# A decoder layer's products with their 576 token columns cut into 512 and 64 instead of 288 and 288

## The chip, the cores and the metric

One core of one Trainium2 chip runs the whole program. The metric is the device time of one execution, in microseconds (us). PE is TensorE (PEld its weight loads), DVE is VectorE, ACT is ScalarE, POOL is GpSimd, SP the engine that issues most DMAs.

## What is computed

One inference step of one decoder layer on 512 prompt tokens and 64 sample tokens (8 sequences of 8), 576 token columns in all. Two branches run on the normed input: a Conformer convolution and a sparse attention whose indexer picks keys by a top-k. They are merged, and a gated feed-forward network with a short convolution follows. Cut to what the products touch:

```
h  = rmsnorm(x) * (1 + sc1) + sh1
z  = h @ w_in                       # 2048 x 4688: za, zg, q, k, v, indexer q and k
a  = za * sigmoid(zg)               # then a depthwise convolution of width 31
o  = concat(conv(a), sparse_attention(q, k, v, indexer)) @ w_out     # 2048 x 2048
x1 = x + gt1 * o
u  = (rmsnorm(x1) * (1 + sc2) + sh2) @ w_up                          # 2048 x 11264
y  = x1 + gt2 * (silu(conv3(u_gate)) * conv3(u_val)) @ w_down        # 5632 x 2048
```

sc, sh and gt (shift, scale, gate) come from a conditioning vector by another product, w_ada.

## The kernel before

Activations lie transposed, channels on the 128 partitions and the 576 tokens in the columns: columns 0 to 511 (SEQ) the prompt, 512 to 575 (NS = 64) the samples. Each product is made in three passes of float32r, high weights by high operand, high by low, low by high. SP fetches a chunk of raw weights (128 x 1024), ACT rounds it to whi (L668), POOL subtracts to get wlo (L604), each with two buffers, and PE multiplies. A chunk's buffers come free when PE has used it.

`unit` (L907 to L923) is the inner loop of all these products. For each weight tile of 128 x 128 and each of the three passes it issues two matmuls with the same weights, one for each half of the columns (TH = 288), into two neighbouring PSUM banks: L919 is the one matmul line. Each matmul instruction brings its own weight load. A product (`gemm`) is two units of 48 matmuls: 96 matmuls, 48 pairs. A down step (`down`) is four parts of 12 matmuls for four output rows.

The order of stages:
- indexer: nine products (the last with 80 output channels), each followed by a rotation on PE
- eight convolution turns of two products. The DVE does the convolution, 31 taps, and top-k work of the indexer between. ACT and PE also make a part of the w_ada product in each turn. `mix` exists once for each engine; ACT takes the sigmoid of the first product (L740), DVE reads the second at L1616 to L1618.
- q/k/v: twelve products, with DVE work for norms, rotation and top-k between
- attention, which the change doesn't touch
- output: sixteen products, `residual` (L1811) on DVE after each
- feed-forward: 22 groups. A group has four products with w_up (quarters q = 0 to 3); `up_out` (L1855) reads each from PSUM. From group 1 on a quarter also has a down step for the group before, whose four parts go to DVE's `residual` one by one. PE starts part nn only when the residual of part nn - 2 is done (s_dy). The groups run two a turn in a loop of ten turns.

`residual` makes the samples' part first (L1817), then the prompt's part, in two instructions because the prompt lies in two banks: 288 columns (L1818) and 224 (L1819), and last an add of 64 columns (L1821).

Helpers: `bank(n)` is a PSUM bank of 512 float32, `pair(n)` the first 288 columns of two banks, `halves` cuts 576 columns in two. Other PE work (norm sums, rotations) keeps `pair`.

Of the kernel before, what the change touches and what calls it, by code (L numbers as in the profile page):

```python
# [9 lines left out]
ACT = mybir.ActivationFunctionType  # L10
ALU = mybir.AluOpType
# [3 lines left out]
D, SEQ, DB, DS = 2048, 512, 8, 8  # L15
NS = DB * DS
T = SEQ + NS
TH = T // 2
# [19 lines left out]
NG, GT = 22, 2  # L38
# [130 lines left out]
def layer_program(nc, x_prompt, x_sample, cache_k, cache_v, cache_kidx, state_conv, state_ffn, page_table,  # L169
# [3 lines left out]
    V, A, G = nc.vector, nc.scalar, nc.gpsimd  # L173
    mm, tr = nc.tensor.matmul, nc.tensor.transpose

    ctx = ExitStack()
    with ctx:
# [30 lines left out]
        tmp = sb("tmp", [128, 2, T])  # L208
# [3 lines left out]
        yS = sb("yS", [128, NS])  # L212
# [13 lines left out]
        XH = at(0, "XH", [128, KT, T], F32R)  # L226
        XL = at(XB, "XL", [128, KT, T], F32R)
# [28 lines left out]
        hist = at(o, "hist", [128, CW - 1 + SEQ])  # L256
# [36 lines left out]
        def bank(n, rows=128, c0=0, c1=512):  # L293
            return ps_all[0:rows, n, c0:c1]

        def pair(n, rows=128):

            return ps_all[0:rows, n:n + 2, 0:TH]

        def k_slot(n):  # L300

# [2 lines left out]
        def halves(ap):  # L304
            return ap.rearrange("p (a b) -> p a b", a=2)
# [328 lines left out]
        def _(act):  # L634
# [99 lines left out]
            def mix(i):  # L734
                u = Tally(U_MIX, i, 12)
                first = isinstance(i, int)
                hi(u, 0, 4)
                act.wait_ge(s_used, u.index(1) + 3)
                w(act, s_a, i)
                A.activation(halves(sg[:, :]), pair(0), ACT.Sigmoid).then_inc(s_sg, 1)  # L740
                if not first:
                    root_var(i - 1)
                ada_rows(i + 8, i + 8)
                act.wait_ge(s_at, i + 1)
                w(act, s_ao, 32 * i)
                A.activation(cvs[0:NS, 0, :], bank(5, NS, 64, 192), ACT.Copy)
                A.activation(cvs[0:30, 1, :], bank(5, 30, 192, 320), ACT.Copy).then_inc(s_ae, 1)
                if not first:
                    silu_conv(i - 1)
# [152 lines left out]
        def _(pe):  # L902
            pe.sem_inc(s_used, 2)

            def unit(u, m, dst, k0, first, last, width=128, kts=8, nn=0, stride=None, opH=None, opL=None, inc=True,
                     operand_from=None):

                stride = stride or width
                s = u.slot(m, 2)
                for k in range(kts):  # L910
                    if operand_from is not None:
                        pe.wait_ge(s_X, operand_from + k0 + k + 1)
                    a = k * stride + nn * 128
                    h, l = whi[:, s, a:a + width], wlo[:, s, a:a + width]
                    for wt, x in ((h, opH), (h, opL), (l, opH)):
                        for t in range(2):
                            st = first and k == 0 and wt is h and x is opH
                            sp_ = last and k == kts - 1 and wt is l
                            ins = mm(dst[:, t, :], wt, x(k0 + k, t), start=st, stop=sp_)  # L919
                if inc:  # L920
                    ins.then_inc(s_used, 1)
                return ins

            XHt = lambda k, t: XH[:, k, t * TH:t * TH + TH]
            XLt = lambda k, t: XL[:, k, t * TH:t * TH + TH]

            def gemm(u, k, slot, rows_=128, operand_from=None):

                for m in range(2):
                    pe.wait_ge(s_lo, u.index(k + m) + 1)  # L930
                    unit(u, k + m, pair(2 * slot, rows_), m * 8, m == 0, m == 1, width=rows_, opH=XHt, opL=XLt,
                         operand_from=operand_from)

            def ada(u, k, nth, halfway=None):
# [428 lines left out]
            def down(u, k, g, par, m, tail=False):  # L1363


                gh = lambda kk, t: gH[:, par, kk, t * TH:t * TH + TH]
                gl = lambda kk, t: gL[:, par, kk, t * TH:t * TH + TH]
                pe.wait_ge(s_lo, u.index(k) + 1)
                for nn in range(4):
                    n = 4 * m + nn  # L1370
                    if nn == 0 and not tail:
                        pe.wait_ge(s_uv, 4 * (g + 1) + m)
                    else:
                        pe.wait_ge(s_dy, 16 * g + (n + 1))
                    ins = unit(u, k, pair(6 if nn % 2 else 2 * (1 - m % 2)), 0, True, True, width=128, kts=GT, nn=nn,
                               stride=512, opH=gh, opL=gl, inc=(nn == 3))
                    if nn < 3:
                        ins.then_inc(s_dq, 1)
# [45 lines left out]
        def _(dve):  # L1424
# [77 lines left out]
            def evac(unit_done, slot, rows_=128):  # L1502

                dve.wait_ge(s_used, unit_done + 3)
                V.tensor_copy(halves(tmp[0:rows_, slot, :]), pair(2 * slot, rows_)).then_inc(s_tmp, 1)
            dve.wait_ge(s_tab, 16)
            evac(Tally(U_IDX).index(1), 0)
            evac(Tally(U_IDX).index(3), 1)
# [99 lines left out]
            def mix(i):  # L1608
                first = isinstance(i, int)
                u = Tally(U_MIX, i, 12)  # L1610
                dve.wait_ge(s_stt, i + 1)
                V.tensor_copy(hs[:, :, 0:CW - 1], bank(5, 128, 0, 240).rearrange("p (b r) -> p b r", b=DB)).then_inc(s_ste, 1)
                dve.wait_ge(s_used, u.index(3) + 3)
                dve.wait_ge(s_sg, i + 1)
                w(dve, s_at, i)
                TT(hist[:, 30:30 + TH], bank(2, 128, 0, TH), sg[:, 0:TH], ALU.mult)  # L1616
                TT(hist[:, 30 + TH:], bank(3, 128, 0, SEQ - TH), sg[:, TH:SEQ], ALU.mult)
                link(TT(yS[:, :], bank(3, 128, SEQ - TH, TH), sg[:, SEQ:T], ALU.mult))  # L1618
                V.tensor_copy(hs[:, :, CW - 1:], by8(yS[:, :])).then_inc(s_a, 1)
                dve.wait_ge(s_a, i + 1)  # L1620
                if not first:
                    norm_group(i - 1)
                bias = vT[:, 0, bass.ds(i + B_DWA, 1)]
                pa, sa = yb[:, 0:SEQ], by8(yb[:, SEQ:T])
                TS(sa, hs[:, :, 0:DS], w_tap(i, 0), bias, ALU.mult, ALU.add)
                link(TS(pa, hist[:, 0:SEQ], w_tap(i, 0), bias, ALU.mult, ALU.add))
                for k in range(1, CW):

                    if k == 7 and not first:
                        norm_group_end(i - 1)  # L1630
                    link.hold(STT(sa, hs[:, :, k:k + DS], w_tap(i, k), sa, ALU.mult, ALU.add))  # L1631
                    last = STT(pa, hist[:, k:k + SEQ], w_tap(i, k), pa, ALU.mult, ALU.add)  # L1632
                    if k < CW - 1:
                        link(last)
                    else:
                        last.then_inc(s_y, 1)
                take_prompt()
# [172 lines left out]

            def residual(n, slot, gate, done, s_out):  # L1811

                a, b_ = bank(2 * slot, 128, 0, TH), bank(2 * slot + 1, 128, 0, SEQ - TH)
                gp = adaT[:, bass.ds(n + gate, 1), 0:1].rearrange("p a c -> p (a c)")
                gs = adaT[:, bass.ds(n + gate, 1), 1:NC].rearrange("p a c -> p (a c)").unsqueeze(2).to_broadcast([128, DB, DS])
                row = xT[:, bass.ds(n, 1), :].rearrange("p a t -> p (a t)")
                link.hold(TT(by8(yS[:, :]), by8(bank(2 * slot + 1, 128, SEQ - TH, TH)), gs, ALU.mult))  # L1817
                STT(row[:, 0:TH], a, gp, row[:, 0:TH], ALU.mult, ALU.add)  # L1818
                STT(row[:, TH:SEQ], b_, gp, row[:, TH:SEQ], ALU.mult, ALU.add)  # L1819
                link.catch()  # L1820
                TT(row[:, SEQ:T], row[:, SEQ:T], yS[:, :], ALU.add).then_inc(s_out, 1)  # L1821
                dve.wait_ge(s_out, done)
# [32 lines left out]
            def up_out(done, g, j, v):  # L1855

                q = 2 * j + v
                dve.wait_ge(s_used, done + 3)
                w(dve, s_fot, 2 * g + j)
                V.tensor_copy(up[:, v, 2:2 + TH], bank(2 * v, 128, 0, TH))  # L1860
                V.tensor_copy(up[:, v, 2 + TH:], bank(2 * v + 1, 128, 0, SEQ - TH))
                V.tensor_copy(us[:, v, :, 0:2], sF[:, q, :].rearrange("p (b r) -> p b r", r=2))
                s_ = by8(bank(2 * v + 1, 128, SEQ - TH, TH))
                V.tensor_copy(uS[:, v, :].rearrange("p (b r) -> p b r", r=2), s_[:, :, DS - 2:])
                V.tensor_copy(us[:, v, :, 2:], s_).then_inc(s_uv, 1)
                dve.wait_ge(s_uv, 4 * g + q + 1)
# [80 lines left out]
```

## Time and profile before

| | us |
|---|---|
| three runs | 3624.88, 3629.68, 3630.54 |
| median | 3629.68 |
| span of the profiled execution | 3632.8 |
| PE busy in it | 3187.5 (88%) |
| PE weight loads busy | 2789.9 (77%) |
| DVE busy | 2054.5 (57%) |
| POOL busy | 1002.3 (28%) |
| ACT busy | 755.7 (21%) |

The profile shows one execution. The span reaches from its first to its last instruction. Matmul durations overlap: a matmul of 288 columns is shown with some 0.30 us, while the next starts 0.13 us after it; so the distances between starts are read here, not the durations. A granted clock of 1.00 is 2.4 GHz, 0.50 is 1.2 GHz.

### The profile page before, as it was taken

The page shows a single profiled execution, that of the slowest core. Times are in us where ns is not written, and L with a number is a line of the kernel's source. Part 1 is how long each engine was busy: PE and PEld are TensorE (multiplying, and loading weights), DVE is VectorE, ACT ScalarE, POOL GpSimd, SP SyncE. Part 2 cuts the span into 40 slices and gives each one's busy share as a digit, 9 for nine tenths or more (in the row PEclk, how much of TensorE's full clock was granted, in tenths as well). Part 3 has the DMA queues.
Part 4 walks back from the last instruction along what each step waited for, and adds up shares of the span by engine and source line. Part 5 has one row for each costly group of instructions (what it writes and reads, how often), then busy time and mean ns, then how long its engine had stood idle before and what let it go on. Part 6 is the DMA issues. An engine that isn't in the chain of part 4 may idle for free.

```text
span 3632.8 us, 59213 instructions
## 1 busy us (share of the span) xinstructions
PE 3187.5 (88%) x21620; PEld 2789.9 (77%) x21623; DVE 2054.5 (57%) x4192; ACT 755.7 (21%) x1192; POOL 1002.3 (28%) x584
## 2 busy tenths in 40 slices
PE   6698877776887777799799999999999999999996
PEld 3294466655873444699799999999999999999996
DVE  2425179999878844300655655555655556555564
ACT  2212222222112212211221211111112112121121
POOL 0031321221230013133233333333333333333331
PEclk9896989888997877899799999999999999999998
DMA  7720244342227455422122222222222222222221
GB/s 235 247 69 21 71 141 130 95 134 78 74 79 255 134 146 156 118 75 75 48 81 76 81 77 77 77 77 77 78 79 80 77 74 80 75 79 77 78 82 65
DMA packets 419657, 356.83 MB, mean 98 GB/s; under 512 B 28785, under 2 KB 338613, under 8 KB 418229
## 3 DMA queue, kind: packets, MB, share of 16 engines
q1 hardware_dynamic: 408626, 327.85, 30.2%
q0 software_dynamic: 8704, 19.27, 1.9%
q10 hardware_dynamic: 2075, 6.34, 0.6%
q8 instruction: 159, 2.61, 0.3%
q14 instruction: 93, 0.75, 0.1%
HBM read 346.15 MB, written 7.96 MB: 97 GB/s over the span
## 4 chain that ended last, share of the span: by engine, by line
PE 66%; DVE 18%; issue 12%; DMA 1%; ACT 1%; POOL 0%; DVEq 0%; SPq 0%; POOLq 0%; ACTq 0%
PE ps L919 56%; DVE yb L1632 5%; DVE xT L1821 2%; PE ps L1053 1%; DVE xT L1819 1%; PE ps L1280 1%; DVE sq L1603 1%; PE ps L1267 1%; DMA raw<-in_w_ada 1%; DVE scD L1731 1%; PE ps L1385 1%; DVE mx L1729 1%; PE ps L1085 1%; DVE yb L1631 1%; PE ps L947 1%
## 5 line engine op out<-in xcount | busy, mean ns | idle before, releaser
L604 POOL TENSOR_TENSOR wlo<-raw,whi 128x1024 fp32r<-128x1024 f32 x370 | 889.4, 2405 | 1931.1 <-ACT whi L668 1931.1
L919 PE MATMUL ps<-XH,whi 128*128 128x288 f32 (+1 forms) x4512 | 997.3, 302 | 82.3 <-POOL wlo L604 64.4
L919 PE MATMUL ps<-XL,whi 128*128 128x288 f32 (+1 forms) x4512 | 979.2, 299 | 0.0
L919 PE MATMUL ps<-XH,wlo 128*128 128x288 f32 (+1 forms) x4512 | 977.5, 298 | 0.0
L919 PEld LDWEIGHTS ps<-XH,whi 128*128 128x128 f32 (+1 forms) x4512 | 739.8, 192 | 95.4 <-POOL wlo L604 61.4
L919 PEld LDWEIGHTS ps<-XL,whi 128*128 128x128 f32 (+1 forms) x4512 | 740.2, 192 | 0.0
L919 PEld LDWEIGHTS ps<-XH,wlo 128*128 128x128 f32 (+1 forms) x4512 | 738.0, 191 | 0.0
L668 ACT ACTIVATE whi<-raw 128x1024 fp32r<-128x1024 f32 x370 | 389.2, 1055 | 1501.0 <-PE ps L919 1474.7
L919 PE MATMUL ps<-gH,whi 128*128 128x288 f32 x1408 | 310.9, 302 | 53.4 <-DVE xT L1821 45.4
L1860 DVE COPY up<-ps 128x288 f32<-128x288 f32 x88 | 40.3, 458 | 532.9 <-PE ps L919 527.0
L919 PE MATMUL ps<-gL,whi 128*128 128x288 f32 x1408 | 300.4, 294 | 0.0
L919 PE MATMUL ps<-gH,wlo 128*128 128x288 f32 x1408 | 300.3, 294 | 0.0
L1817 DVE TENSOR_TENSOR yS<-ps,adaT 128x64 f32<-128x64 f32 x368 | 82.9, 225 | 363.3 <-PE ps L919 353.1
L919 PEld LDWEIGHTS ps<-gH,whi 128*128 128x128 f32 x1408 | 223.9, 188 | 74.0 <-DVE xT L1821 65.7
L947 PE MATMUL ps<-raw,csT 128*32 128x512 f32 x768 | 179.7, 695 | 62.6 <-DMA raw<-in_w_ada 52.5
L919 PEld LDWEIGHTS ps<-gL,whi 128*128 128x128 f32 x1408 | 226.3, 188 | 0.0
L919 PEld LDWEIGHTS ps<-gH,wlo 128*128 128x128 f32 x1408 | 225.7, 188 | 0.0
L1844 DVE TENSOR_SCALAR tmp<-up,vT 128x512 f32<-128x512 f32 x88 | 197.3, 2242 | 42.7 <-issue 28.3
L1632 DVE SCALAR_TENSOR_TENSOR yb<-hist,vT,yb 128x512 f32<-128x512 f32 x240 | 196.0, 817 | 0.0
L1818 DVE SCALAR_TENSOR_TENSOR xT<-ps,adaT,xT 128x288 f32<-128x288 f32 (+1 forms) x368 | 187.1, 508 | 0.0
L1819 DVE SCALAR_TENSOR_TENSOR xT<-ps,adaT,xT 128x224 f32<-128x224 f32 (+1 forms) x368 | 162.7, 442 | 0.0
L390 POOL DMA_DIRECT2D Vp<-in_cache_v x128 | 68.7, 537 | 330.9 <-issue 330.9
(277 smaller groups left out, 2876.8 us busy)
## 6 DMA issues: line engine op xcount, KB each, us to landing
raw<-in_w_ada SPq DMA_DIRECT2D x192, 512.0 KB, 4.6
raw<-in_w_up SPq DMA_DIRECT2D x176, 512.0 KB, 4.1
raw<-in_w_down SPq DMA_DIRECT2D x88, 512.0 KB, 3.6
raw<-in_w_in SPq DMA_DIRECT2D x72, 512.0 KB, 5.5
Vp<-in_cache_v POOLq DMA_DIRECT2D x128, 128.0 KB, 3.0
raw<-in_w_out SPq DMA_DIRECT2D x32, 512.0 KB, 3.9
Kp<-in_cache_k SPq DMA_DIRECT2D x64, 128.0 KB, 2.7
KpB<-in_cache_k SPq DMA_DIRECT2D x64, 128.0 KB, 2.9
```

The costliest lines, as they stand in the source:

```text
L390: eng.dma_start(dst(k), cache[0, bass.ds(pg, 1)].rearrange("a s g d -> s (a g d)" if len(cache.shape) == 5 else "a s d -> s (a d)")).then_ ...
L604: G.tensor_tensor(wlo[:, u.slot(m, 2), 0:width], raw[:, u.slot(m, 4), 0:width], whi[:, u.slot(m, 2), 0:width].bitcast(F32), ALU.subtract). ...
L668: A.activation(whi[:, u.slot(m, 2), 0:width], raw[:, u.slot(m, 4), 0:width], ACT.Copy)\
L919: ins = mm(dst[:, t, :], wt, x(k0 + k, t), start=st, stop=sp_)
L947: ins = mm(ps_all[g:g + 32, bk, :], csT[:, kt, :], raw[:, s, kt % 2 * 512:kt % 2 * 512 + 512], start=kt < 4, stop=kt >= KT - 4)
L1632: last = STT(pa, hist[:, k:k + SEQ], w_tap(i, k), pa, ALU.mult, ALU.add)
L1817: link.hold(TT(by8(yS[:, :]), by8(bank(2 * slot + 1, 128, SEQ - TH, TH)), gs, ALU.mult))
L1818: STT(row[:, 0:TH], a, gp, row[:, 0:TH], ALU.mult, ALU.add)
L1819: STT(row[:, TH:SEQ], b_, gp, row[:, TH:SEQ], ALU.mult, ALU.add)
L1821: TT(row[:, SEQ:T], row[:, SEQ:T], yS[:, :], ALU.add).then_inc(s_out, 1)
L1844: link.hold(TS(pa, up[:, v, 0:SEQ], tap(0), bias, ALU.mult, ALU.add))
L1860: V.tensor_copy(up[:, v, 2:2 + TH], bank(2 * v, 128, 0, TH))
```

## The change

Everywhere that `unit` writes a product, the columns are cut at 512: the first matmul of a pair takes the 512 prompt columns into one bank, the second the 64 sample columns into the next bank. The number of matmuls, weight loads and columns stays. What reads a product from PSUM follows: where the prompt lay in two banks it lies in one, so two DVE instructions become one (L1616/L1617, L1818/L1819, L1860/L1861), and where one instruction read both halves at once (the sigmoid L740 and the evacuation copy L1505) there are now two.

```diff
+        def product(n, rows=128):
+
+            return bank(n, rows), bank(n + 1, rows, 0, NS)
...
-                A.activation(halves(sg[:, :]), pair(0), ACT.Sigmoid).then_inc(s_sg, 1)
+                A.activation(sg[:, 0:SEQ], bank(0), ACT.Sigmoid)
+                A.activation(sg[:, SEQ:T], bank(1, 128, 0, NS), ACT.Sigmoid).then_inc(s_sg, 1)
...
-                            ins = mm(dst[:, t, :], wt, x(k0 + k, t), start=st, stop=sp_)
+                            ins = mm(dst[t], wt, x(k0 + k, t), start=st, stop=sp_)
...
-            XHt = lambda k, t: XH[:, k, t * TH:t * TH + TH]
-            XLt = lambda k, t: XL[:, k, t * TH:t * TH + TH]
+            XHt = lambda k, t: XH[:, k, SEQ * t:SEQ + NS * t]
+            XLt = lambda k, t: XL[:, k, SEQ * t:SEQ + NS * t]
...
-                gh = lambda kk, t: gH[:, par, kk, t * TH:t * TH + TH]
-                gl = lambda kk, t: gL[:, par, kk, t * TH:t * TH + TH]
+                gh = lambda kk, t: gH[:, par, kk, SEQ * t:SEQ + NS * t]
+                gl = lambda kk, t: gL[:, par, kk, SEQ * t:SEQ + NS * t]
...
-                V.tensor_copy(halves(tmp[0:rows_, slot, :]), pair(2 * slot, rows_)).then_inc(s_tmp, 1)
+                V.tensor_copy(tmp[0:rows_, slot, 0:SEQ], bank(2 * slot, rows_))
+                V.tensor_copy(tmp[0:rows_, slot, SEQ:T], bank(2 * slot + 1, rows_, 0, NS)).then_inc(s_tmp, 1)
...
-                TT(hist[:, 30:30 + TH], bank(2, 128, 0, TH), sg[:, 0:TH], ALU.mult)
-                TT(hist[:, 30 + TH:], bank(3, 128, 0, SEQ - TH), sg[:, TH:SEQ], ALU.mult)
-                link(TT(yS[:, :], bank(3, 128, SEQ - TH, TH), sg[:, SEQ:T], ALU.mult))
+                TT(hist[:, 30:], bank(2), sg[:, 0:SEQ], ALU.mult)
+                link(TT(yS[:, :], bank(3, 128, 0, NS), sg[:, SEQ:T], ALU.mult))
...
-                STT(row[:, 0:TH], a, gp, row[:, 0:TH], ALU.mult, ALU.add)
-                STT(row[:, TH:SEQ], b_, gp, row[:, TH:SEQ], ALU.mult, ALU.add)
+                STT(row[:, 0:SEQ], bank(2 * slot), gp, row[:, 0:SEQ], ALU.mult, ALU.add)
...
-                V.tensor_copy(up[:, v, 2:2 + TH], bank(2 * v, 128, 0, TH))
-                V.tensor_copy(up[:, v, 2 + TH:], bank(2 * v + 1, 128, 0, SEQ - TH))
+                V.tensor_copy(up[:, v, 2:], bank(2 * v))
```

## Rows read from the trace of the kernel before

**Rows 1.** The page: busy time of each engine, and the granted clock in 40 slices
```profile
PE 3187.5 (88%) x21620; PEld 2789.9 (77%) x21623; DVE 2054.5 (57%) x4192; ACT 755.7 (21%) x1192; POOL 1002.3 (28%) x584
...
PEclk9896989888997877899799999999999999999998
```

**Rows 2.** The page: shares of the chain that ended last, by engine and line
```profile
PE 66%; DVE 18%; issue 12%; DMA 1%; ACT 1%; POOL 0%; DVEq 0%; SPq 0%; POOLq 0%; ACTq 0%
PE ps L919 56%; DVE yb L1632 5%; DVE xT L1821 2%; PE ps L1053 1%; DVE xT L1819 1%; PE ps L1280 1%; DVE sq L1603 1%; PE ps L1267 1%; DMA raw<-in_w_ada 1%; DVE scD L1731 1%; PE ps L1385 1%; DVE mx L1729 1%; PE ps L1085 1%; DVE yb L1631 1%; PE ps L947 1%
```

**Rows 3.** Stretches, L919 alone: us, PE busy (count), PEld busy, clock, DMA, GB/s
```profile
165.30:288.00 122.70, 118.51 (x864) 116.35 (x864) 0.99 0.26 70
439.10:853.20 414.10, 221.00 (x1537) 219.16 (x1537) 0.87 0.44 125
...
1507.10:1725.80 218.70, 210.97 (x1536) 207.35 (x1536) 0.99 0.28 78
1739.70:3597.70 1858.00, 1738.64 (x12672) 1703.27 (x12672) 0.98 0.25 75
```

**Rows 4.** Chain of waits, output stage: start us, us, what; fifteen products alike
```profile
1549.19 12.69 PE ps L919 x96
```

**Rows 5.** Timeline of PE in a slow stretch, and all engines in it (PEclk 0.50)
```profile
2985.14 0.68 PE L919 MATMUL ps<-XL,whi 128*128 128x288 f32 x2
2985.62 0.68 PE L919 MATMUL ps<-XH,wlo 128*128 128x288 f32 x2
...
2984.60:2987.00 2.40, 2.40 (x12) 2.40 (x11) 2.04 (x5) 0.00 (x0) 0.00 (x0) 0.50 0.69 225
```

**Rows 6.** Groups of loads (busy us, mean ns); timeline of the 80-channel product
```profile
L919 PEld LDWEIGHTS ps<-XL,whi 128*128 128x128 f32 x4480 | 735.7, 192 | 0.0
...
L919 PEld LDWEIGHTS ps<-XH,wlo 128*80 128x80 f32 x32 | 4.5, 148 | 0.0
...
275.42 0.43 PE L919 MATMUL ps<-XL,whi 128*80 128x288 f32 x2
...
277.26 0.43 PE L919 MATMUL ps<-XH,wlo 128*80 128x288 f32 x2
```

**Rows 7.** Timeline of weight loads: eight with short matmuls; two after a stall
```profile
3064.80 0.96 PEld L1385 LDWEIGHTS ps<-ident,sN 16*128 16x128 f32 x8 [0.22 <-issue]
...
3001.05 0.30 PEld L919 LDWEIGHTS ps<-gH,whi 128*128 128x128 f32 x2 [0.76 <-DVE xT L1821]
```

**Rows 8.** Half a feed-forward group, L919 alone: columns as in rows 3
```profile
3024.78:3064.43 39.65, 38.60 (x288) 37.90 (x287) 1.00 0.28 81
```

**Rows 9.** Timeline of ACT, POOL and DVE before a restart of PE
```profile
2997.39 1.06 ACT L668 ACTIVATE whi<-raw 128x1024 fp32r<-128x1024 f32 x1 [5.29 <-PE ps L919]
...
2998.53 2.39 POOL L604 TENSOR_TENSOR wlo<-raw,whi 128x1024 fp32r<-128x1024 f32 x1 [3.95 <-ACT whi L668]
...
2999.90 1.10 DVE L1821 TENSOR_TENSOR xT<-xT,yS 128x64 f32<-128x64 f32 x1
```

**Rows 10.** Waits: engine line, waited for: us in total, times, longest
```profile
PE ps L919 <- DVE XL L1481: 18.0, 15, 9.2
```

**Rows 11.** Timeline of PE and DVE, end of a convolution turn's products
```profile
669.60 0.43 PE L919 MATMUL ps<-XH,wlo 128*128 128x288 f32 x2
...
672.59 0.45 DVE L1616 TENSOR_TENSOR hist<-ps,sg 128x288 f32<-128x288 f32 x1
```

**Rows 12.** Two stretches of the q/k/v stage, L919 alone: columns as in rows 3
```profile
932.50:974.00 41.50, 38.88 (x288) 38.22 (x287) 0.99 0.38 102
...
996.90:1068.60 71.70, 65.45 (x480) 64.19 (x479) 0.99 0.25 71
```

**Rows 13.** Groups of loads: those of transposes
```profile
L984 PEld LDWEIGHTS ps<-ident,xN 128*128 128x128 f32 x64 | 7.0, 142 | 5.0 <-issue 5.0
```

**Rows 14.** Chain of waits: after the loop's turn, and half a group later
```profile
2982.93 16.02 PE ps L919 x108
...
3024.78 14.29 PE ps L919 x108
```

More of the change, by code:

```diff
@@ L930, in gemm @@
                     pe.wait_ge(s_lo, u.index(k + m) + 1)
-                    unit(u, k + m, pair(2 * slot, rows_), m * 8, m == 0, m == 1, width=rows_, opH=XHt, opL=XLt,
+                    unit(u, k + m, product(2 * slot, rows_), m * 8, m == 0, m == 1, width=rows_, opH=XHt, opL=XLt,
                          operand_from=operand_from)
@@ L1374, in down @@
                         pe.wait_ge(s_dy, 16 * g + (n + 1))
-                    ins = unit(u, k, pair(6 if nn % 2 else 2 * (1 - m % 2)), 0, True, True, width=128, kts=GT, nn=nn,
+                    ins = unit(u, k, product(6 if nn % 2 else 2 * (1 - m % 2)), 0, True, True, width=128, kts=GT, nn=nn,
                                stride=512, opH=gh, opL=gl, inc=(nn == 3))
@@ L1811, in residual @@
             def residual(n, slot, gate, done, s_out):
-                a, b_ = bank(2 * slot, 128, 0, TH), bank(2 * slot + 1, 128, 0, SEQ - TH)
                 gp = adaT[:, bass.ds(n + gate, 1), 0:1].rearrange("p a c -> p (a c)")
@@ L1816, in residual @@
                 row = xT[:, bass.ds(n, 1), :].rearrange("p a t -> p (a t)")
-                link.hold(TT(by8(yS[:, :]), by8(bank(2 * slot + 1, 128, SEQ - TH, TH)), gs, ALU.mult))
-                STT(row[:, 0:TH], a, gp, row[:, 0:TH], ALU.mult, ALU.add)
-                STT(row[:, TH:SEQ], b_, gp, row[:, TH:SEQ], ALU.mult, ALU.add)
+                link.hold(TT(by8(yS[:, :]), by8(bank(2 * slot + 1, 128, 0, NS)), gs, ALU.mult))
+                STT(row[:, 0:SEQ], bank(2 * slot), gp, row[:, 0:SEQ], ALU.mult, ALU.add)
                 link.catch()
@@ L1859, in up_out @@
                 w(dve, s_fot, 2 * g + j)
-                V.tensor_copy(up[:, v, 2:2 + TH], bank(2 * v, 128, 0, TH))
-                V.tensor_copy(up[:, v, 2 + TH:], bank(2 * v + 1, 128, 0, SEQ - TH))
+                V.tensor_copy(up[:, v, 2:], bank(2 * v))
                 V.tensor_copy(us[:, v, :, 0:2], sF[:, q, :].rearrange("p (b r) -> p b r", r=2))
-                s_ = by8(bank(2 * v + 1, 128, SEQ - TH, TH))
+                s_ = by8(bank(2 * v + 1, 128, 0, NS))
                 V.tensor_copy(uS[:, v, :].rearrange("p (b r) -> p b r", r=2), s_[:, :, DS - 2:])
```

## The prediction, made blind

> **What bounds the kernel now.** I read the shares of the engines first. TensorE is busy for 88% of the span and its clock stands near full speed in nearly every slice [rows 1]. The chain of work that ended last says whether that matters: 66% of it is PE, and 56% of the span is the one matmul line L919, the line that the change rewrites [rows 2]. A table by stage then shows where its 17,760 matmuls lie and how tightly they are packed [rows 3]: the indexer products (864), the eight convolution turns (1536), the q/k/v products (twelve of 96, 1152), the output product (1536) and the feed-forward stage (12,672 in 1858 us). The last is half of the kernel, and L919 fills 94% of it. So what matters is the time that L919 needs for one pair of matmuls (the two column parts of one weight tile), and in which stages a longer or shorter pair moves the end.
>
> **The pair now.** A product of 96 matmuls, 48 pairs, takes 12.69 us in the output stage, with nothing else on PE between [rows 4]: 12.69/48 = 0.2644 us a pair, 0.1322 a matmul. 288 columns at 2.4 GHz are 0.120, so 0.012 is on top. At the granted clock of 0.50 a pair takes 0.48, that is 288 columns at 1.2 GHz exactly and nothing on top [rows 5]. Each matmul also has its own weight load, 128 columns in 0.192 us from start to end, hidden under the matmul before. That the matmul and not the load sets the pace is seen in the last indexer product: its stationary operand has 80 columns, its loads take 0.148 instead of 0.192, and seven pairs still take 277.26 - 275.42 = 1.84 us, 0.263 each [rows 6].
>
> **The pair after.** Columns per pair stay 576, matmuls and loads stay two.
>
> The long matmul: 512/2.4 = 0.2133, and the 0.012 on top is either a fixed cost (0.2255) or grows with the columns (0.1322/288 x 512 = 0.2350). Only one width is in the trace, so I take the middle, 0.230, and keep both ends. The load of the short matmul starts when the long one does and is hidden.
>
> The short matmul: 0.027 to 0.039 of its own. But the load for the next long matmul can only start when the short one starts: in the stream every load waits for the start of the matmul ahead of it although its engine is free earlier (a load takes 0.192 and still none runs two matmuls ahead). What does a load cost when nothing is long enough to hide it? The row for that is L1385, eight loads of 128 columns with matmuls of 16 columns: 0.96 us from the first start to the last end, so (0.96 - 0.19)/7 = 0.110 from one to the next. The same shows in L919 itself after a stall, when two loads together take 0.30, so the second begins 0.30 - 0.19 = 0.11 after the first [rows 7]. With the few ns from a matmul's start to the next load's I take 0.112. The upper bound is 0.132, the spacing that loads have in the stream today; the lower is 0.039, all hidden. The L919 restart is the nearest row, so 0.112 stands. Even a short matmul that cost as much per column as four long ones (0.107) would be covered by it.
>
> Pair after: 0.230 + 0.112 = 0.342 (0.337 to 0.367 by the bounds above with the load uncovered). That is +0.078 us a pair. The even split hides two loads under two matmuls of 0.132; the uneven one leaves 0.2 us of cover for one load and almost none for the other.
>
> **Stage by stage.**
>
> Feed-forward, groups 1 to 21. Half a group (two products and two down steps) is 288 matmuls, 144 pairs, in 39.65 us [rows 8]; 144 x 0.2644 = 38.07, so 1.58 goes into two stalls. Each is the third part of a down step waiting for the residual of the first, DVE L1821. That add of 64 columns takes 1.10 us there and ends just after the POOL subtraction that runs beside it; POOL's began when ACT had made whi from the raw weights, and ACT began when the product ended. From there to PE's restart are 3001.05 - 2997.39 = 3.66 us [rows 7, 9], against 24 matmuls (3.17 us) of cover. After the change 12 pairs cover 4.10 us, and the residual needs one DVE instruction less, so both stalls vanish. Half a group then takes 144 x 0.342 = 49.25, +9.60; 42 of them: **+403**. Nothing else is late then: DVE is the next busiest engine, with 57% of the span [rows 1], and PE's longer steps give it more room.
>
> Feed-forward, the rest. Group 0 has four products, the first paced by DVE's operands (PE waits 18.0 us for XL [rows 10]), so it hides its own 3.7; three products and the last four down steps are 144 + 96 pairs: 240 x 0.078 = **+19**.
>
> Output product: PE runs without a gap, 768 x 0.078 = **+60**.
>
> Indexer: 384 x 0.078 = 30, and the 48 pairs with 80 stationary columns, whose load is shorter by 0.044: 48 x (0.230 + 0.068 - 0.263) = 2. **+32**.
>
> Convolution turns: DVE bounds six of eight. In such a turn the product ends at 669.60 + 0.43 = 670.03 and DVE takes it up at 672.59 [rows 11], a cover of 2.57 (the other five such turns read alike, 2.1 to 3.2, 14.5 for all six). What starts a product hangs on DVE's previous turn through ACT and POOL, so the loop is as long as one product more. A turn's 96 pairs grow by 7.5: 8 x 7.5 - 14.5 = **+45**. DVE's two reads of the product become one, some 0.1 us less a turn, against one activation more on ACT beside the second product.
>
> q/k/v: of twelve products eight stand back to back or next to the chain's PE pieces (932.5 to 974.0 and from 996.9 on [rows 12]): 8 x 48 x 0.078 = 30. The first two overlap DVE's last convolution, some 3 us of cover, 7.5 - 3 = 4.5. The other two end 4 us or more before they are wanted and cost nothing. **+34**.
>
> DVE edits: the evacuation copies become two instructions instead of one (about 0.1 to 0.2 us each, some ten on the path), the residuals and gate reads become fewer; together about 0.
>
> Sum: 403 + 19 + 60 + 32 + 45 + 34 = **+593 us**. The profiled span is 3632.8, 3.1 above the median of the runs; 3632.8 + 593 - 3.1 = **4223 us**. About 8660 pairs move the end, so 0.01 us a pair is 87 us: with a pair of 0.334 (nothing but 0.222 + 0.112) 4154, with 0.367 4440.
>
> **The rivals.**
>
> A, faster: the loads stay hidden, because PE loads further ahead than I read, and the 0.012 on top belongs to each switch rather than to columns. Then a pair is 576 columns, 0.240, plus about 0.005, 0.0195 less than now; on the 7870 pairs where PE is the bound that is -153 us: 3475. It decides if a load beside a short matmul costs under 0.05. For it: L919's loads never wait visibly today. Against: L1385's loads at 0.110 with nothing else in the way. [...] With the 0.012 fixed and the loads hidden the pair is 0.2255 + 0.039 = 0.2645 and nothing changes at all: 3630.
>
> B, half the price: the load's second half is not needed before the matmul. The transposes' loads of the same 128 columns take 0.142, not 0.192 [rows 13], 0.05 less; a load would then cost 0.06, a pair 0.29, and the stalls stay in part: 42 x (144 x 0.29 + 0.4 - 39.65) = 107, the other stages some 50: 3790. Against it: L919's own restart at 0.11.
>
> C, the clock falls: PE streams columns for 0.240 of each 0.342, against 0.240 of 0.264. Where the clock fell in the feed-forward stage, PE had stood still at the loop's turn, and the 108 matmuls after it took 16.02 us instead of 14.29 [rows 14], about 2 us a fall. One more in every half group: 42 x 2 = +84, 4307. At 0.50 throughout that stage a pair would be 0.427 + 0.22 = 0.65 and the time over 6000. [...]
>
> **How the numbers follow.** My forecast (load uncovered, pair 0.334 to 0.367) 0.80; B 0.08; A 0.04, its neutral form 0.03; C beyond 4440 0.05. A measurement of this kernel tells about 0.2% from no change. Faster 0.04, same 0.03, slower 0.93. The range is the forecast's bounds, 4154 to 4440, stretched a little downward for short loads: 4130 to 4440.
>
> **What would show it.** In L919's rows after: long matmuls 0.23 apart from their short partner, 0.11 from the short one to the next long; half a group at 49 us with no wait for DVE xT; waits of hist for PE in all eight convolution turns; a clock still near 1.0 in the feed-forward stage. The forecast is wrong if the load that follows a short matmul starts before it (A), or if a product of 48 pairs takes 14 us (B) or over 18 us (C) instead of 16.4.

## The result, and the profile after

The changed kernel takes 4235.22 us (median; 4229.32 to 4241.56) against 3629.26: a ratio of 1.1669, 95% interval 1.1653 to 1.1686. That is 606 us more. Its profiled span is 4227.7 us, 594.9 over the span before, and the traces below account for those 594.9. The 11 us between the two figures are spread between executions: the profiled one before was longer than every timed one, the one after was the shortest of its four.

The page after, the parts that answer to [rows 1, 2] (L924 is the old L919):

```profile
PE 3862.8 (91%) x21620; PEld 3097.7 (73%) x21623; DVE 1977.3 (47%) x3749; ACT 762.5 (18%) x1200; POOL 1001.5 (24%) x584
...
PEclk9896888888988778997999999999999999999998
...
PE 82%; issue 8%; DVE 5%; DMA 2%; ACT 1%; POOL 1%; SPq 0%; POOLq 0%; ACTq 0%; DVEq 0%
```

The trace shows the same 21,620 matmuls and 21,623 loads, TensorE is busier in time, and the chain that ended last is now 82% PE instead of 66%. DVE has 443 instructions fewer and nearly drops out of the chain (18% to 5%). In these slices the clock looks much as it did; the convolution turns, further down, are the exception.

The stages, L924 alone (us, PE busy and count, PEld busy, clock, DMA, GB/s), as [rows 3]:

```profile
160.80:318.40 157.60, 152.88 (x863) 129.77 (x864) 0.97 0.20 55
468.90:923.10 454.20, 294.60 (x1535) 254.24 (x1536) 0.86 0.37 105
945.10:1190.30 245.20, 204.92 (x1152) 175.67 (x1152) 0.94 0.21 57
1617.70:1899.10 281.40, 272.63 (x1536) 235.16 (x1536) 0.98 0.22 61
1913.00:4192.80 2279.80, 2222.25 (x12672) 1924.74 (x12672) 0.98 0.21 61
```

Feed-forward went from 1858.0 to 2279.8 us. The pair is seen in the timeline of one stretch (start us, us, engine line op; x2 is a long and a short one together). The third row is the second load of the first row's two, seen alone in another window:

```profile
3500.41 0.30 PEld L924 LDWEIGHTS ps<-XH,whi 128*128 128x128 f32 x2
3500.44 0.50 PE L924 MATMUL ps<-XH,whi 128*128 128x512 f32 x2
...
3500.52 0.19 PEld L924 LDWEIGHTS ps<-XH,whi 128*128 128x128 f32 x1
...
3500.75 0.30 PEld L924 LDWEIGHTS ps<-XL,whi 128*128 128x128 f32 x2
3500.78 0.50 PE L924 MATMUL ps<-XL,whi 128*128 128x512 f32 x2
```

The load for the long matmul starts at 3500.41, the one for the short at 3500.52, the next pair's first at 3500.75. So 0.11 us pass with a load that only the short matmul of the pair before can cover, and 0.23 with the long matmul and the load hidden under it: 0.34 a pair, where in [rows 4] it was 0.264. The loads give this away, not the recorded starts of the matmuls: the long one is recorded from 3500.44, beside its own open load.

Half a feed-forward group, chain of waits (start us, us, what):

```profile
2054.47 49.44 PE ps L924 x288
```

L919's waits before, in the window 1834 to 3560 us of the feed-forward stage (for whom: us, times, longest), and what is left of L924's after, in the whole stage behind its first group:

```profile
PE ps L919 <- DVE xT L1821: 44.3, 84, 0.6
...
PE ps L924 <- DVE gL L1875: 8.0, 1, 8.0
```

49.44 instead of 39.65 [rows 8], in one piece: the waits for DVE xT, two in each half group before, are gone.

### The profile page after: what moved, and what is told of

Read it like the earlier page. It is cut to its first block, busy times and chain, and to the rows that moved or that the text cites. A ratio compares the mean times of both kernels' runs of the same rounds, so it can differ in the third digit from the quotient of the medians.

```text
span 4227.7 us, 58762 instructions
## 1 busy us (share of the span) xinstructions
PE 3862.8 (91%) x21620; PEld 3097.7 (73%) x21623; DVE 1977.3 (47%) x3749; ACT 762.5 (18%) x1200; POOL 1001.5 (24%) x584
## 4 chain that ended last, share of the span: by engine, by line
PE 82%; issue 8%; DVE 5%; DMA 2%; ACT 1%; POOL 1%; SPq 0%; POOLq 0%; ACTq 0%; DVEq 0%
PE ps L924 73%; DMA raw<-in_w_ada 1%; PE ps L952 1%; PE ps L1058 1%; PE ps L1285 1%; PE ps L1272 1%; POOL wlo L608 1%; DVE scD L1736 1%; DVE mx L1734 1%; PE ps L1090 1%; DMA out<-tmp 1%; PE ps L1390 1%; PE ps L1350 0%; PE ps L960 0%; PE ps L1235 0%
## 5 line engine op out<-in xcount | busy, mean ns | idle before, releaser
L924 PE MATMUL ps<-XH,whi 128*128 128x64 f32 (+2 forms) x4512 | 1174.2, 342 | 78.4 <-POOL wlo L608 64.8
L924 PE MATMUL ps<-XL,whi 128*128 128x64 f32 (+2 forms) x4512 | 1167.6, 340 | 0.0
L924 PE MATMUL ps<-XH,wlo 128*128 128x64 f32 (+2 forms) x4512 | 1165.9, 340 | 0.0
L924 PEld LDWEIGHTS ps<-XH,whi 128*128 128x128 f32 (+1 forms) x4512 | 696.7, 194 | 190.2 <-POOL wlo L608 61.4
L924 PEld LDWEIGHTS ps<-XL,whi 128*128 128x128 f32 (+1 forms) x4512 | 694.3, 194 | 105.0
L924 PEld LDWEIGHTS ps<-XH,wlo 128*128 128x128 f32 (+1 forms) x4512 | 692.9, 194 | 104.9
L1863 DVE COPY up<-ps 128x512 f32<-128x512 f32 x88 | 60.9, 692 | 854.4 <-PE ps L924 844.8
L924 PE MATMUL ps<-gH,whi 128*128 128x512 f32 (+1 forms) x1408 | 358.0, 335 | 8.0 <-DVE gL L1875 8.0
L924 PE MATMUL ps<-gL,whi 128*128 128x512 f32 (+1 forms) x1408 | 358.0, 335 | 0.0
L924 PE MATMUL ps<-gH,wlo 128*128 128x512 f32 (+1 forms) x1408 | 358.0, 335 | 0.0
L1822 DVE SCALAR_TENSOR_TENSOR xT<-ps,adaT,xT 128x512 f32<-128x512 f32 (+1 forms) x368 | 273.0, 742 | 0.0
L924 PEld LDWEIGHTS ps<-gH,whi 128*128 128x128 f32 x1408 | 211.9, 190 | 39.5 <-DVE gL L1875 8.2
L924 PEld LDWEIGHTS ps<-gH,wlo 128*128 128x128 f32 x1408 | 211.9, 190 | 31.5
L924 PEld LDWEIGHTS ps<-gL,whi 128*128 128x128 f32 x1408 | 212.0, 190 | 31.4
```

The lines of the kernel that those rows point to most:

```text
L924: ins = mm(dst[t], wt, x(k0 + k, t), start=st, stop=sp_)
L1822: STT(row[:, 0:SEQ], bank(2 * slot), gp, row[:, 0:SEQ], ALU.mult, ALU.add)
L1863: V.tensor_copy(up[:, v, 2:], bank(2 * v))
```

## The experiments

**e1: cut at 384.** Parts of 384 and 192, everything that reads a product cut there too. The kernel of the change, made general:

```diff
+CUT = 384
...
-            return bank(n, rows), bank(n + 1, rows, 0, NS)
+            return bank(n, rows, 0, CUT), bank(n + 1, rows, 0, T - CUT)
...
-            XHt = lambda k, t: XH[:, k, SEQ * t:SEQ + NS * t]
+            XHt = lambda k, t: XH[:, k, CUT * t:CUT + (T - CUT) * t]
...
```

> The kernel with the columns cut at 384: parts of 384 and 192 (all that reads the products cut there too). Theory (the load after a short matmul lies open, 0.112 us): a pair is 384 columns, 0.173, plus the larger of 192 columns (0.088) and 0.112, so 0.285 us; half a feed-forward group 41 to 42 us, time about 3755 us (3700 to 3800). Rival 1 (a short matmul is itself slow, some four times the cost per column, which 64 columns can't tell from the load): 192 columns cost 0.32, a pair 0.49, time near 5500. Rival 2 (the long matmul is what became slow, 0.31 for 512 columns as the distance of the recorded starts reads): a pair about 0.32, time near 4050.

Measured: 3773.83 us, ratio 1.0416 (1.0387 to 1.0445). A product in the output stage, chain of waits:

```profile
1655.73 13.63 PE ps L925 x96
```

13.63/48 = 0.284 us a pair, 0.285 expected. The short part has three times the columns that it has in the change, and the pair is shorter by 0.059. So a short matmul isn't slow in itself (rival 1 asked for 0.49), and the pair isn't the 0.32 of rival 2 either: what counts is how far the short part falls below a load. Half a feed-forward group, L925 alone, just misses the 41 to 42 us expected, because two waits for a residual's add stay in it:

```profile
2997.45:3039.68 42.23, 41.65 (x288) 40.96 (x288) 1.00 0.26 76
```

**e2: cut at 320.** The same with CUT = 320: parts of 320 and 256.

> Cut at 320: parts of 320 and 256. Theory: both parts are longer than a load, so a pair is 576 columns again, 0.259 to 0.265 us, and the time 3600 to 3640, no change beyond 0.5%. If the extra 0.012 us of a matmul grows with the columns or is fixed makes no difference here. Rival 2 (wide matmuls are slow): slower by more than 1%.

Measured: 3625.93 us, ratio 1.0000 (0.9984 to 1.0017).

```profile
1659.86 12.64 PE ps L925 x96
```

0.263 us a pair, as with 288 and 288. Unevenness alone costs nothing while both parts are as long as a load. This kernel also carries the split copies and activations of the change, so those edits cost nothing that shows.

**e3: half the weight columns.** The change as it is, but the feed-forward products take half of each weight tile:

```diff
-                            ins = mm(dst[t], wt, x(k0 + k, t), start=st, stop=sp_)
+                            ins = mm(dst[t][0:some], wt[:, 0:some], x(k0 + k, t), start=st, stop=sp_)
```

with some = 64 there and 128 (80) elsewhere.

> The changed kernel (512 and 64), but every feed-forward product uses only 64 of the 128 columns of its weight tile: half of the output channels are left out there, matmuls, moving columns and instructions stay as they are, and a weight load has half the columns. Theory: the open load costs 0.055 to 0.06 instead of 0.112, a pair 0.285 to 0.295, half a group 42 to 43 us, time 3900 to 3960. Rivals 1 and 2 (the matmul itself is slow): no change, 4235.

Measured: 3955.16 us, ratio 1.0911 (1.0873 to 1.0948). The number of matmuls and their moving columns are those of the change (each fills half of its output rows); the loads are half as wide, and 280 us are gone. Over the feed-forward stage the median distance from the long matmul's load to the short one's falls from 0.108 us in the changed kernel to 0.055; from there to the next load it stays, 0.236 and 0.235. Half a group, L925 alone:

```profile
3030.81:3073.57 42.76, 42.34 (x288) 27.59 (x286) 1.00 0.25 76
```

The chain of waits in it:

```profile
3030.81 15.73 PE ps L925 x108
...
3047.36 1.08 DVE xT L1825
...
3048.49 19.44 PE ps L925 x132
```

42.76 instead of 49.44 us. With a product of 48 pairs in some 14 us there is less cover, and PE waits again for the 64-column add, which takes 1.08 us, as in [rows 9]. The changed kernel has a small case of the same: its indexer product with 80 weight columns, after one with 128, in the chain of waits:

```profile
286.63 16.43 PE ps L924 x96
...
304.11 14.52 PE ps L924 x96
```

(16.43 - 14.52)/48 = 0.040 us less for 48 columns less. Before, the 80-column product's pairs took as long as all others [rows 6]; a load costs by its columns only when it lies open.

**e4: the kernel before, without the stall.** 288 and 288; the gated sample part of a residual goes to free PSUM columns instead of yS:

```diff
-                link.hold(TT(by8(yS[:, :]), by8(bank(2 * slot + 1, 128, SEQ - TH, TH)), gs, ALU.mult))
+                yP = bank(2 * slot + 1, 128, 448, 512)
+                link.hold(TT(by8(yP), by8(bank(2 * slot + 1, 128, SEQ - TH, TH)), gs, ALU.mult))
...
-                TT(row[:, SEQ:T], row[:, SEQ:T], yS[:, :], ALU.add).then_inc(s_out, 1)
+                TT(row[:, SEQ:T], row[:, SEQ:T], yP, ALU.add).then_inc(s_out, 1)
```

> The kernel before (288 and 288), with the gated sample part of each residual kept in free PSUM columns of the product's second bank instead of in yS, so that the add of 64 columns reads PSUM and SBUF. Theory (that add ends only when POOL's subtraction ends, and PE's two stalls in half a feed-forward group hang on it): the add takes 0.2 instead of 1.1 us, the stalls go, half a group takes 38.2 us instead of 39.65, time about 3565 us (3555 to 3580). Rival: the stall comes from the residual's length or from something else, 3629.

Measured: 3572.16 us, ratio 0.9849 (0.9825 to 0.9873). The add beside POOL's subtraction in the timeline:

```profile
2958.75 2.39 POOL L604 TENSOR_TENSOR wlo<-raw,whi 128x1024 fp32r<-128x1024 f32 x1 [3.95 <-ACT whi L668]
...
2960.13 0.21 DVE L1822 TENSOR_TENSOR xT<-xT,ps 128x64 f32<-128x64 f32 x1
```

A half group in the chain of waits:

```profile
2983.39 38.08 PE ps L919 x288
```

POOL runs until 2961.14, and the add starts and ends within that, in 0.21 us. With both operands in SBUF it took 1.10 and ended just after POOL [rows 9]. That PSUM is not simply the quicker source is seen over all 368 adds, first the kernel before, then this one (ns, shortest/median/longest):

```profile
L1821 DVE TENSOR_TENSOR xT<-xT,yS x368: 214/216/1148, 1524.0 to 3598.7; 128x64 f32<-128x64 f32 x176, 128x64 f32 x8
...
L1822 DVE TENSOR_TENSOR xT<-xT,ps x368: 206/208/214, 1519.5 to 3536.5; 128x64 f32<-128x64 f32 x176, 128x64 f32 x8
```

The median hardly moves; only the long ones are gone. Half a group is 38.08, which is 144 x 0.2644, with no stall. This kernel is 1.5% faster than the one before, with an interval clear of 1, and so beats both.

**e5: the same edit on the changed kernel.**

> The changed kernel (512 and 64) with the gated sample part of each residual in free PSUM columns, as in e4. Theory: with the longer pairs 24 matmuls cover the chain over ACT, POOL and DVE (4.1 against 3.66 us), the two stalls are gone already, so the same edit that gave the kernel before 53 us gives nothing here: 4235 within 10 us, half a group 49.4 us as in the changed kernel. Rival: part of the stalls is still there, hidden in the longer pair; then 20 to 50 us less.

Measured: 4242.46 us, ratio 1.1691 (1.1672 to 1.1711), against 1.1669 (1.1653 to 1.1686) without the edit: nothing. A half group in the chain:

```profile
2062.70 49.44 PE ps L924 x288
```

So the 53 us that the edit gives before are inside the change's result already: the longer pairs hide that stall.

**e6: the even cut in the first three stages.** `gemm` takes 288 and 288 for indexer, convolution turns and q/k/v, and their readers are those of before; output and feed-forward stay at 512 and 64:

```diff
+            XHe = lambda k, t: XH[:, k, t * TH:t * TH + TH]
+            XLe = lambda k, t: XL[:, k, t * TH:t * TH + TH]
...
+                if even:
+                    for m in range(2):
+                        pe.wait_ge(s_lo, u.index(k + m) + 1)
+                        unit(u, k + m, (bank(2 * slot, rows_, 0, TH), bank(2 * slot + 1, rows_, 0, TH)), m * 8, m == 0, m == 1,
+                             width=rows_, opH=XHe, opL=XLe, operand_from=operand_from)
+                    return
```

> The changed kernel, but the indexer, the convolution turns and q/k/v keep parts of 288 and 288; only output and feed-forward are cut at 512. By the sum of the prediction the three stages give back 32 + 45 + 34 = 111: 4124. By the distances of the stages in the two traces they give back 34 + 62 + 19 = 115, the 19 being 30 up to the end of q/k/v's last product and 11 less in the attention that follows: 4120. If the shorter attention came from the change, it is 437 to 439 us again here, from q/k/v's last product to the output's first; if it is chance, it lies anywhere from 427 to 439. The eight convolution turns take 414 to 415 us again, their products 27 to 28 us each with 3 to 6 us at the lower clock.

Measured: 4120.61 us, ratio 1.1347 (1.1322 to 1.1371); 115 us less than the changed kernel. The convolution turns take 414.2 us, their products 27.1 to 28.1 each with 3.8 to 6.2 us at the lower clock, as before. From q/k/v's last product to the output's first it is 435.1 us, which settles neither of the two answers.

## Why the prediction was right

Stage by stage, by the distances between the stages' first products in the two traces (q/k/v and feed-forward: from the first to the last product):

| | predicted, us | measured, us |
|---|---|---|
| pair | 0.342 | 0.343 (49.44/144) |
| feed-forward, all | +403 + 19 | +421.8 (2279.8 - 1858.0) |
| output | +60 | +62.7 |
| indexer | +32 | +34.3 |
| convolution turns | +45 | +62.1 |
| q/k/v | +34 | +30.1 |
| attention, start and end | 0 | -16.1 |
| sum | +593 | +594.9 |

**The pair.** 0.230 + 0.112 came out as 0.236 + 0.108, the median distances between loads at full clock over the whole trace. The sum is right to 0.002 because the two errors nearly cancel, which is luck. That the addition is an open load, and neither the short nor the long matmul, was argued from the eight loads of L1385 and is shown by e1 to e3: the pair follows the larger of the short part and a load, and the open part shrinks with the load's columns: 0.040 for 48 fewer, and with 64 fewer a median of 0.290 for the pair in e3 (0.345 in the changed kernel).

**Fixed or by the columns.** The term left open, the 0.012 on top of 288 columns, can be read from the widths that the runs have. The median distances from one load to the next while a part runs, at full clock, are 0.117, 0.132, 0.146, 0.176 and 0.236 us for 256, 288, 320, 384 and 512 columns; 192 take 0.088 in e1's product with 80 weight columns, the one place where the load is short enough to show it. Over the columns at 2.4 GHz that is 0.008 for 192, then 0.010, 0.012, 0.013, 0.016 and 0.023. So it grows with the columns, in proportion as far as these widths tell: the upper end, 0.2350, was the right one, and the middle was 0.006 short. The range's lower end used 0.222 for the long matmul, below both ends, without a derivation; no run shows it.

**The stalls.** 3.66 us of chain against 4.10 of cover held: e4 shows that the chain through POOL was the stall, e5 that the cover hides it, e3 that it comes back when the pair falls to 0.29. The Trainium skill, "SBUF — State Buffer", section "SBUF: two separate sides", says that a DVE instruction with two SBUF inputs and a GpSimd one that reads SBUF shut each other out for a whole instruction. The 1.10 us with two SBUF operands and the 0.21 us with one agree with it.

**The convolution turns** are the mis-sized term, 62 for 45. The cover was about right: between the products the turns got 12.5 us shorter (14.5 expected), and DVE now waits for PE in all eight:

```profile
DVE hist L1622 <- PE ps L924: 99.7, 8, 40.2
```

But the products grew by 74.6 us instead of 60. The start of the products in the same turn, in stretches of 5 to 7 us. First the kernel before, all engines (us, then PE's busy time and count; the clock is the figure ahead of the last two):

```profile
589.10:595.00 5.90, 5.86 (x24) 5.86 (x25) 5.46 (x8) 0.00 (x0) 2.31 (x1) 0.50 0.63 175
595.00:600.00 5.00, 5.00 (x40) 5.00 (x39) 4.28 (x10) 1.06 (x1) 0.41 (x1) 0.99 0.01 3
```

The changed kernel, L924 alone (the clock in the same place):

```profile
645.60:652.40 6.80, 6.75 (x21) 5.79 (x22) 0.50 0.53 154
652.40:659.20 6.80, 6.80 (x25) 5.75 (x25) 0.56 0.00 0
```

Each product starts after PE has stood still, at the lower clock. Before, the clock was up after 3 to 6 us; now it stays at 0.50 for 4 to 13, though PE pauses nowhere in these stretches: 63.6 us in the eight products instead of 35.0, by the trace's clock record. At 0.50 a pair takes 0.640 instead of 0.343, so 28.6 x (1 - 0.343/0.640) = 13 us of the 14.6. I had priced a turn's products at the full clock alone. The longer stay goes with the cut: e6, with even pairs there, is back at 3.8 to 6.2 us a product, and over all traces the eight products spend 34 to 39 us at 0.50 in the five kernels with parts of 192 columns or more in that stage, and 56 to 64 in the three with 512 and 64 (the changed one, e3, e5). What in the uneven pair keeps the clock down is not shown. What starts the next product also changed, as the chain of that turn shows: in this turn it no longer runs through DVE's convolution but through a fetch of w_ada:

```profile
645.64 39.08 PE ps L924 x192
685.77 1.84 PE ps L952 x12
...
689.94 5.90 DMA raw<-in_w_ada
```

**What stays open.** The last row of the table is -4.5 at the start, -11.4 from q/k/v's last product to the output's first, and the rest at the end of the program. The change touches no work there but the copy of q/k/v's last product out of PSUM, now two instructions of 0.69 and 0.21 us instead of one of 0.76. That middle stretch took 438.8 us before, 427.4 after, and 433.8 in e3 and e5, which share the change there; 437.8, 439.0 and 436.5 in e4, e2 and e1, 435.1 in e6. Some of it differs between kernels that are alike there (427.4 to 433.8 with 512 and 64 ahead of it, 435.1 to 438.8 with 288 and 288), and yet the three with 512 and 64 are the three shortest; whether the change has a share isn't settled. The 16.1 us cancel the excess of the convolution turns, so the closeness of the sums, 593 and 594.9, is partly luck.

**The rivals.** A (all loads hidden) and B (half a load open; its 107 us are 105 by its own terms) fell with the load rows, where 0.11 us lie open. C (a lower clock in the feed-forward stage) fell with that stage's clock, 0.98 as before. C's idea was right in another place: the clock cost some 13 us in the convolution turns.

## What to carry to other kernels

Where each matmul brings its own weight load, compare every moving part with a load. In these runs the time of a part is the larger of its columns and the load that follows, 0.108 us for 128 weight columns, and a cut that makes one part long buys nothing back for the short one. Parts from 256 columns up were free, 192 cost 4% of the kernel and 64 cost 17%. Before a slower engine's price is added up, look for what its longer steps will cover, and for the stretches where it starts at the lower clock.

## What I had not expected of the hardware

- In the convolution turns the clock's rise took longer with pairs of 512 and 64 than of 288 and 288: up to 13 us at 0.50 in one product, against 3 to 6.
- In these traces the recorded start of a matmul whose load lies open stands beside the load's start, not at its end: a long one is shown 0.03 us after the short one. The distances between loads are the ones to read there.
- An add of 64 columns on DVE took 1.10 us beside POOL's subtraction instead of 0.22, and that cost 53 us of the kernel before; one operand in PSUM was enough to be rid of it.
